# Second block's mixer: merge strips begun on linear attention's tiles, and the score maxima brought in as diagonal blocks

### Which function is being tuned?

```python
def attention_branch(q, k, v, gq, gk, cos, sin):
    ...
    def block(qblk):
        s = jnp.einsum('bkgqd,bksd->bkgqs', qblk, kh)
        p = jax.nn.softmax(s, axis=-1)
        return jnp.einsum('bkgqs,bksd->bkgqd', p.astype(vh.dtype), vh)
    ...
def mixer(z, w_in, gla_w2, gla_b2, gla_gn, q_norm, k_norm, w_pa, w_pb, b_merge, w_out, cos, sin):
    ...
    a = gla_branch(q_a, k_a, v_a, r_a, lr_f, lr_b, gla_w2, gla_b2, gla_gn)
    b = attention_branch(q_b, k_b, v_b, q_norm, k_norm, cos, sin)
    y = (jax.nn.sigmoid(g_a + b_merge[0]) * (a @ w_pa)
         + jax.nn.sigmoid(g_b + b_merge[1]) * (b @ w_pb))
    return y @ w_out
```

### What does the change do?

For the maxima, no rows are made. For each of the 40 steps VectorE multiplies the identity by the column of maxima, which gives a diagonal block of up to 128x128 in `NM`; three heads' worth of blocks are kept. `ON` is a full matrix of -1, so the same matmul adds minus the maximum of each column to every row of scores. The DMAs, `max_columns` and `max_rows` are gone. For the merge, TensorE computes the first halves (the `a` tiles) of strips 0 and 1 before the last values of attention and after them, and then their second halves, the last tile of strip 0 behind `ml2_ready` 4; the remaining six strips are as before. The projection's first strip waits for `yl` tile by tile, and its eight strips are unrolled. In `merge`, VectorE's `split_lo` comes ahead of the product except in the last round, where it comes last, and ScalarE's first gates no longer wait for `ml2_ready`.

```diff
-            def max_rows(h):
-                ...
-                for part in range(2):
-                    for t, (c0, n) in enumerate(TILES2):
-                        row, col = NM[part:part + 1, h % 2, c0:c0 + n], NC[0:n, h % 2, part, t:t + 1]
-                        sp.dma_start(row.bitcast(F32), col.bitcast(F32), allow_slow_non_contiguous=True).then_inc(nm_in, 16)
...
# ScalarE, merge
-                act.wait_ge(ml2_ready, at(4, 4))
                 for c in range(KT):
                     for g in range(2):
                         nc.scalar.activation(GT[:, 2 * c + g, :], GT[:, 2 * c + g, :], ACT.Tanh, scale=0.5,
                                              bias=gain(G_BM + 8 * g, c)).then_inc(gate_act, 1)
+                    if c == 0:
+                        act.wait_ge(ml2_ready, at(4, 4))
                     split_hi()
...
# VectorE
-            def max_columns(h):
-                ...
+            def max_block(s):
+                h, t = s // 5, s % 5
+                c0, nq = TILES2[t]
+                dve.wait_ge(s2_max, at(STEPS2, s + 1))
+                if h >= 3:
+                    dve.wait_ge(t2_full, at(STEPS2, 5 * (h - 2)))
+                nc.vector.tensor_scalar(NM[0:nq, h % 3, c0:c0 + nq], con[0:nq, K_ID:K_ID + nq], MX2[0:nq, h % 2, t:t + 1], None,
+                                        ALU.mult).then_inc(mxd_ready, 1)
...
# VectorE, attention2
                 for n in range(STEPS2 + 4):
                     if n + AHEAD < STEPS2:
                         maxima(n + AHEAD)
-                        if (n + AHEAD) % 5 == 4:
-                            max_columns((n + AHEAD) // 5)
+                    if n + AHEAD - 1 < STEPS2:
+                        max_block(n + AHEAD - 1)
...
# VectorE, merge
                          evacuated, ev)
+                    if c < KT - 1:
+                        split_lo()
                     link(nc.vector.tensor_tensor(T0[:, :], G0, G1, ALU.add), prod_ready, prod)
-                    split_lo()
                     dve.wait_ge(fh_ready, fhr.up())
                     link(nc.vector.scalar_tensor_tensor(yl[:, c, :], T0[:, :], 0.5, yh[:, c, :].bitcast(F32),
                                                         ALU.mult, ALU.subtract), ff_ready, ffr)
+                    if c == KT - 1:
+                        split_lo()
...
# GpSimd
-                link(nc.gpsimd.memset(ON[:, :].bitcast(F32), 0.0), pool_step, steps)
-                settle(pool)
-                nc.gpsimd.memset(ON[0:2, :].bitcast(F32), 1.0)
-                nc.gpsimd.memset(MX2[:, :, :], 0.0).then_inc(ones2_ready, 1)
+                nc.gpsimd.memset(ON[:, :].bitcast(F32), -1.0).then_inc(ones2_ready, 1)
...
# TensorE
+            def merge_tiles(k, bank, tiles):
+                p = (strip[0] + k) % 2
+                for t in tiles:
+                    w, v = whi[p][:, t * P:(t + 1) * P], wlo[p][:, t * P:(t + 1) * P]
+                    for x, (ww, part) in enumerate(((w, mh), (w, ml), (v, mh))):
+                        for b, t0, tn in halves(TALL):
+                            ins = mm(bank[:, b, 0:tn], ww, part[:, t, t0:t0 + tn], start=t % 4 == 0 and x == 0,
+                                     stop=t % 4 == 3 and x == 2)
+                return ins
+
+            def merge_first_half(k):
+                pe.wait_ge(hi_ready, hi.up())
+                pe.wait_ge(lo_ready, lo.up())
+                if k == 0:
+                    pe.wait_ge(gl_ready, at(4, 4))
+                    pe.wait_ge(s2_max, at(STEPS2, STEPS2))
+                merge_slots.append(next_slot())
+                merge_tiles(k, merge_slots[-1], range(4))
+
+            def merge_second_halves():
+                pe.wait_ge(ml2_ready, at(4, 3))
+                pe.wait_ge(on2_ready, at(HEADS2, HEADS2 - 1))
+                merge_tiles(0, M[:, 0:2, :], range(4, 7))
+                pe.wait_ge(ml2_ready, at(4, 4))
+                merge_tiles(0, M[:, 0:2, :], [7]).then_inc(strip_done, 1)
+                merge_tiles(1, M[:, 2:4, :], range(4, KT)).then_inc(strip_done, 1)
+                strip[0] += 2
...
# TensorE, attention2
                     if t == 0:
-                        pe.wait_ge(nm_in, at(160 * HEADS2, 160 * (h + 1)))
+                        pe.wait_ge(mxd_ready, at(STEPS2, 5 * (h + 1)))
...
                     if n < STEPS2:
                         scores_t(n)
+                    if n == STEPS2:
+                        merge_first_half(0)
                     if 0 <= n - 2:
                         values(n - 2)
-                pe.wait_ge(ml2_ready, at(4, 4))
+                merge_first_half(1)
+                merge_second_halves()
...
# TensorE, layer2
-                pe.wait_ge(gl_ready, at(4, 4))
-                for c in range(KT):
+                for c in range(2, KT):
                     multiply([([(k, mh, ml, k) for k in range(4)], next_slot(), TALL),
                               ([(k, mh, ml, k) for k in range(4, 8)], M[:, 2 * (c % 2):2 * (c % 2) + 2, :], TALL)])
-                pe.wait_ge(ff_ready, ffr.up(KT))
-                with loop(pe, KT // 2, [(hi, 2), (lo, 2), (ev, 2)]):
-                    for _ in range(2):
-                        project(TALL, yh, yl)
+                merged = lambda: pe.wait_ge(ff_ready, ffr.up())
+                for c in range(KT):
+                    multiply([([(k, yh, yl, k) for k in range(KT)], next_slot(), TALL)], per_tile=None if c else merged)
```

More of the change, by code:

```diff
@@ L264, in build @@
                 KL = sb("k_lo_twice", [P, 2, TALL], F32R, cc)
-                ON = sb("ones_rows", [P, P], F32R, cc)
+                ON = sb("minus_ones", [P, P], F32R, cc)
                 MX2 = sb("maxima2", [P, 2, 5], F32, cc)
-                NC = sb("max_columns", [P, 2, 2, 5], F32R, cc)
-                NM = sb("max_rows", [P, 2, TALL], F32R, cc)
+                NM = sb("max_blocks", [P, 3, TALL], F32R, cc)
                 VH = sb("v_ones_hi", [P, 5, 2, P], F32R, cc)
@@ L378, in build @@
         kk_ready, kl_ready = sem("kk_ready"), sem("kl_ready")
-        s2_full, s2_max, mxh_ready, mxn_ready, nm_in = sem("s2_full"), sem("s2_max"), sem("mxh_ready"), sem("mxn_ready"), sem("nm_in")
+        s2_full, s2_max, mxd_ready = sem("s2_full"), sem("s2_max"), sem("mxd_ready")
         t2_full, p2_ready, phi_ready, plo_ready, pv2_done = (sem("t2_full"), sem("p2_ready"), sem("phi_ready"),
@@ L606, in _ @@
                 strips(first, IN2, w0 - first)
-                for h in range(HEADS2):
-                    max_rows(h)
                 strips(first + IN2, MERGE2 + KT, w0 - first)
@@ L2125, in mixer2 @@
                 strip_out(GT[:, 8, :])
-                dve.wait_ge(ones2_ready, at(2, 1))
+                dve.wait_ge(go_full, at(4, 4))
                 maxima(0)
@@ L2145, in mixer2 @@
                 maxima(4)
-                max_columns(0)
+                dve.wait_ge(ones2_ready, at(2, 2))
+                for s in range(4):
+                    max_block(s)
                 split_lo()
@@ L2150, in mixer2 @@
                 maxima(5)
+                max_block(4)
                 split_lo()
@@ L2153, in mixer2 @@
                 maxima(6)
+                max_block(5)
                 split_lo()
@@ L2161, in mixer2 @@
                 maxima(7)
+                max_block(6)
                 split_lo()
@@ L2183, in out @@
                                             ALU.mult).then_inc(on2_ready, 1)
+                link(nc.vector.tensor_scalar(par[:, G_BM:G_BM + 16], par[:, G_BM:G_BM + 16], 0.5, None, ALU.mult), half_bias, hb)
                 for n in range(STEPS2 + 4):
@@ L2196, in merge @@
                 dve.wait_ge(ml2_ready, at(4, 4))
-                link(nc.vector.tensor_scalar(par[:, G_BM:G_BM + 16], par[:, G_BM:G_BM + 16], 0.5, None, ALU.mult), half_bias, hb)
                 for c in range(KT):
@@ L3207, in mixer2 @@
                 all_evacuated()
+            merge_slots = []
+            def merge_tiles(k, bank, tiles):
[23 more added lines that the diff above has]
+                strip[0] += 2
             def attention2():
+                assert slot[0] % 2 == 0
                 pe.wait_ge(g_ln, at(4, 4))
@@ L3221, in scores_t @@
                     if t == 0:
-                        pe.wait_ge(nm_in, at(160 * HEADS2, 160 * (h + 1)))
+                        pe.wait_ge(mxd_ready, at(STEPS2, 5 * (h + 1)))
                     for a in range(2):
-                        ins = mm(acc[1][0:nk, a, 0:HALF], ON[:, 0:nk], NM[:, h % 2, HALF * a:HALF * a + HALF],
+                        ins = mm(acc[1][0:nk, a, 0:HALF], ON[:, 0:nk], NM[:, h % 3, HALF * a:HALF * a + HALF],
                                  start=False, stop=True)
```

### What does the profiler show before the change?

How to read it: one execution, slowest core, us unless ns; L and a number is a source line. 1 busy time by engine, 2 the same in 40 slices (tenths; PEclk the granted TensorE clock), 3 DMA queues, 4 the chain that set the end, 5 groups by cost and what they waited for, 6 DMA issues and landing times.

```text
span 3912.5 us, 64051 instructions
## 1 busy us (share of the span) xinstructions
PE 3724.2 (95%) x24602; PEld 3372.3 (86%) x24602; DVE 2452.9 (63%) x3356; ACT 1571.6 (40%) x2691; POOL 803.7 (21%) x715
## 2 busy tenths in 40 slices
PE   8989999998999999999998989999999999898998
PEld 5767887685788799999988989999999998898998
DVE  4657763675775486664355586778666435558667
ACT  3534332353433254453133354455445313335444
POOL 1111110020111053310003053325331000305332
PEclk9999999998999999999899999999999989999999
DMA  3112233111223222332110222332233211022233
GB/s 112 49 60 75 96 98 108 60 49 60 86 91 102 97 82 97 98 100 65 49 60 12 81 84 98 103 103 82 97 99 99 67 44 60 12 81 87 96 99 103
DMA packets 125503, 313.31 MB, mean 80 GB/s; under 512 B 49376, under 2 KB 49504, under 8 KB 124992
## 3 DMA queue, kind: packets, MB, share of 16 engines
q1 hardware_dynamic: 124688, 304.68, 24.2%
q0 software_dynamic: 560, 5.09, 0.4%
HBM read 307.48 MB, written 2.10 MB: 79 GB/s over the span
## 4 chain that ended last, share of the span: by engine, by line
PE 84%; issue 6%; DVE 5%; ACT 2%; SPq 2%; POOL 2%; DMA 1%; DVEq 0%; POOLq 0%; ACTq 0%
PE acc L2464 35%; PE misc L2909 21%; PE acc L2930 13%; PE acc L2554 4%; SPq L574 2%; PE acc L2888 1%; PE misc L2464 1%; DVE t_lo L1774 1%; PE misc L2483 1%; PE misc L3088 1%; POOL probs_hi L2286 1%; DMA max_rows<-max_columns 1%; PE acc L2537 1%; PE misc L3063 1%; PE misc L3077 1%
## 5 line engine op out<-in xcount | busy, mean ns | idle before, releaser
L637 ACT CAST w_hi<-stage 128x1024 fp32r<-128x1024 f32 x312 | 325.6, 1045 | 888.8 <-PE acc L2464 731.2
L2464 PE MATMUL acc<-x_hi,w_hi 128*128 128x264 f32 (+1 forms) x2144 | 600.8, 333 | 40.8 <-DVE w_lo L1329 10.4
L2464 PE MATMUL acc<-x_lo,w_hi 128*128 128x264 f32 (+1 forms) x2144 | 593.2, 330 | 0.0
L2464 PE MATMUL acc<-x_hi,w_lo 128*128 128x264 f32 (+1 forms) x2144 | 591.6, 329 | 0.0
L1329 DVE TENSOR_TENSOR w_lo<-stage,w_hi 128x1024 fp32r<-128x1024 f32 x312 | 422.9, 1356 | 214.3 <-ACT w_hi L637 205.1
L1759 DVE TENSOR_TENSOR w_lo<-stage,w_hi 128x512 fp32r<-128x512 f32 (+1 forms) x432 | 368.7, 856 | 160.0 <-ACT w_hi L960 156.4
L2464 PEld LDWEIGHTS acc<-x_hi,w_hi 128*128 128x128 f32 x2144 | 368.6, 195 | 91.2 <-issue 22.3
L960 ACT CAST w_hi<-stage 128x512 fp32r<-128x512 f32 (+1 forms) x432 | 261.1, 605 | 345.1 <-PE acc L2930 293.7
L2464 PEld LDWEIGHTS acc<-x_lo,w_hi 128*128 128x128 f32 x2144 | 367.5, 194 | 33.2
L2464 PEld LDWEIGHTS acc<-x_hi,w_lo 128*128 128x128 f32 x2144 | 367.6, 194 | 32.9
L2909 PE MATMUL misc<-t_hi,w_hi 128*128 128x264 f32 x1280 | 366.2, 286 | 0.0
(11 more groups left out here) (381 smaller groups left out, 8059.2 us busy)
## 6 DMA issues: line engine op xcount, KB each, us to landing
stage<-weights SPq DMA_DIRECT2D x568, 512.0 KB, 3.3
rotary_decay<-tables POOLq DMA_DIRECT2D x2, 2048.0 KB, 8.6
x<-x_in SPq DMA_DIRECT2D x4, 512.0 KB, 7.7
lse_rows<-lse_columns SPq DMA_DIRECT2D x128, 0.5 KB, 2.0
max_rows<-max_columns SPq DMA_DIRECT2D x128, 0.5 KB, 2.0
out<-x SPq DMA_DIRECT2D x8, 256.0 KB, 2.1
rotary_masks<-tables SPq DMA_DIRECT2D x2, 784.0 KB, 4.4
params<-params SPq DMA_DIRECT2D x2, 279.0 KB, 3.8
```

The costliest lines, as they stand in the source:

```text
L637: nc.scalar.copy(whi[p][:, :], stage[p][:, :]).then_inc(hi_ready, 1)
L2464: ins = mm(ps[:, b, 0:tn], ww, act_[:, kt, t0:t0 + tn], start=start and n == 0 and q == 0, stop=stop and n == last and q == 2)
```

### How long did it take before?

| | before |
|---|---|
| median of 3 runs | 3914.06 us (3913.98 to 3914.77) |
| the profiled execution | 3914.62 us, its span 3912.5 us |
| TensorE busy | 3724.2 us (95%) |
| VectorE busy | 2452.9 us (63%) |
| ScalarE busy | 1571.6 us (40%) |
| GpSimd busy | 803.7 us (21%) |
| chain that ended last: TensorE's share | 84% |
| mean granted TensorE clock | 0.973 |

### Did it help?

Change in run time: -1.0%.

| | before | after |
|---|---|---|
| median | 3914.02 us (3913.62 to 3914.77, 4 runs) | 3868.9 us (3866.79 to 3874.06, 4 runs) |
| the profiled execution, its span | 3914.62 us, 3912.5 us | 3868.80 us, 3867.0 us |
| TensorE busy | 3724.2 us (95%) | 3706.8 us (96%) |
| VectorE busy | 2452.9 us | 2460.2 us |
| mean granted clock | 0.973 | 0.979 |

The ratio is 0.9898, 95% interval 0.9885 to 0.9911: 45.1 us faster. The time forecast was 3876 us with 3868 to 3888 as its range.

A forecast was written before the change was run, and what follows sets the result against it. TensorE sets the pace in the second block's attention, busy 18.5 of 20 us. Savings of 4.9 + 7.3 + 7.3 - 0.4 = 19.1 us per layer, 38 us in all, gave 3876 us, range 3868 to 3888.

The forecast's parts named there:

- three seams: Per layer of the second block's attention: DMA waits for maxima 4.9 us, attention's end 7.3 us, projection 7.3 us.
- the half clock: TensorE's slow matmuls after waits, 0.22 us each instead of 0.12; some 2.5 us lost at attention's end and at the projection.
- Maxima by diagonal blocks: In attention, blocks made three steps ahead need no DMA and remove six waits for rows of maxima, 4.9 us per layer.
- The way to end slower: VectorE's chain of maxima and lower parts paces every step, 0.6 us more on each of 80: 3952 us; slower, chance 0.02.
- Attention's start: VectorE's added operations where TensorE waits for maxima at the start of attention: 0.4 us taken off the gain per layer.
- First halves of two merge strips under the last head's chain: At attention's end, two first halves and three second-half tiles cover the chain, even 2 us later: 7.3 us per layer.
- The projection's first strip tile by tile: At the projection, a wait per tile lets seven tiles (5.1 us) run ahead of the last: 7.3 us per layer.
- The sum of the seams: Over the rewritten attention, merge and projection: 4.9 + 7.3 + 7.3 - 0.4 = 19.1 us per layer, 38 us in all.
- The step that failed: Outside the rewritten stretch the prediction gave no term; it said only that the work itself stays, through the same matmuls.

### Why was the prediction right, and where it was off?

The forecast was 38 us from three seams; the measurement was 45.1 us (3914.02 to 3868.9 us, ratio 0.9898, 0.9885 to 0.9911), at the fast edge of the range of 3868 to 3888 us. **The main cause is that TensorE no longer stands still at three places of each softmax attention layer of the second block, and no longer runs slowly behind two of them**: from the first scores of the attention loop to the statistics after the projection, TensorE took 201.65 and 202.09 us before and 181.63 and 181.56 us after, 40.5 us in all, and 181.57 and 181.56 us in a second profile. Its idle time there fell from 20.5 to 6.6 us per layer, and the rest is the half clock (a granted clock of 0.50). The other 4.6 us are not the mechanism's: that the median stayed 0.9 us inside the range is luck, and one of its four runs, 3866.79 us, lay outside.

- **Maxima by diagonal blocks.** It was said that the DMA of the rows cost TensorE 4.9 us per layer, that a block made by VectorE three steps ahead costs none, and that VectorE had room. It held: in layer 0 the steps up to the last scores took 5.1 us less (82.04 to 76.93 us), TensorE's idle time in them went from 5.1 to 0.4 us, no wait for a DMA is left in them, and VectorE went from 14.35 to 17.30 us busy of 20 without holding TensorE up. With the blocks alone in the old kernel the whole attention and projection took 10.5 us less over two layers, 9.0 us of it idle time. The way to end slower, VectorE becoming the pacer, fell with that.
- **Attention's start.** It was put at 0.4 us more, since VectorE's extra operations lie ahead of the maxima TensorE waits for. It measured 0.41 us (4.13 to 4.54 us) and 0.40 us. Half of it is the blocks: with them alone it was 0.2 us (4.33 us). The other half is an operation that the change moved there from the merge, the halving of the gates' biases, 0.17 us long and right before the maxima, which the forecast's reason did not name.
- **First halves of two merge strips under the last head's chain.** The forecast: 7.3 us per layer, of them 4.85 us idle and 2.5 us half clock, with the chain 2 us late. After the change the chain ran 2.0 us late behind the first half but ended 0.8 us before the tile that needs it. With all merge strips put back behind the last head, the layers took 6.7 us more each, 13.4 us in all: 4.8 us idle, with the wait of 4.15 us back, and 1.9 us for a half clock that lasted 3.6 us.
- **The projection's first strip tile by tile.** The forecast: 7.3 us per layer. With the wait for all lower parts of the merged tiles (`y_lo`) put back, the rest of the change staying, the layers took 6.5 and 6.4 us more; the wait was 3.88 us, and the half clock lasted from 2185.32 to 2190.77 us. The 0.87 us that this wait is short of the old 4.75 us have two parts. VectorE's weight split, which the change also put behind the last `y_lo`, is 0.34 us: from the product to `y_lo` it took 1.89 us before and takes 1.55 us now. The other 0.53 us lie between the end of `y_lo` and TensorE's first matmul, 0.59 us before and 0.06 us now; before, instructions that set up a loop ran in between. So unrolling that loop seems to be worth 0.5 us per layer, a part of the gain and not the main one; no run changed it by itself.
- **The sum of the seams.** 38 us were forecast, 40.5 us came. Per layer the idle time was forecast at 4.9 + 0.69 + 4.15 + 4.75 - 0.4 = 14.1 us and fell by 13.8 and 13.9 us. The term that was too small is the half clock: 2 x 2.5 = 5.0 us were forecast, and TensorE's busy time for the same matmuls fell by 6.2 and 6.7 us. By the forecast's own reading 5.6 us at the half clock behind the projection's wait cost 2.8 us and not 2.5; and in layer 1 the old kernel ran at the half clock for another 3.4 us within the attention's steps (3399.25 to 3402.67 us, granted clock 0.50), right behind a wait of 1.7 us for the rows of maxima. The three parts put in or taken back one by one (10.5, 13.4, 12.9 us) give 36.8 us. Of the 3.7 us that are missing, 1.7 us are the split's place and the loop, the moved operation at attention's start takes back 0.4 us, and 2.4 us are half clock, which is not the same each time: behind the same wait of 4.15 us it lasted 5.7 and 4.65 us in the two layers of the kernel before, 3.7 us with the blocks alone and 3.6 us with only the merge put back.
- **The step that failed** is the silent one, that all that the change leaves alone keeps its time. The linear attention of layer 1 took 254.16 us before and 248.15 us after with TensorE's instructions unchanged; nothing in the forecast allowed for that. It is no part of the gain that can be counted on: the changed kernel run again took 254.25 us there and 3874.90 us in all, and against a profile of the kernel before that took as long in its linear attention (254.17 and 254.31 us) the change was worth 40.4 us. What remains open is why the granted clock differs there, and whether the shorter time comes more often after the change.

The traces show matmuls of 264 columns starting 0.22 us apart behind a wait of 3.88 to 4.75 us, at a granted clock of 0.50, and 0.12 us apart after that, at 1.00. The Trainium skill's page "TensorE: Matmul & The Clock Gate" (Part 1) lists two states of the array's clock for this, 1.2 GHz when it has been idle and 2.4 GHz after activity. The traces agree at the seams. In linear attention they do not, and the measurement decides: there the granted clock was 0.50 with TensorE busy 6.82 of 6.82 us (3117.94 to 3124.76 us of the changed kernel's first profile).

The Trainium skill's page "DMA: Bandwidth & Descriptors" (the anatomy of one DMA, by GpSimd's path) puts a fixed cost of about 2.0 us on each transfer, most of it for its completion. The trace of the kernel before agrees for SyncE's small ones: a row of maxima landed 2.0 us after its issue in the median (1.7 to 3.0 us). Ten of them per head, each holding the queue for 0.60 us in the median, are why the rows came late: for the last head of layer 0 the columns were ready at 2121.63 us, the tenth transfer was issued by 2128.04 us, the last row landed at 2129.46 us, and TensorE, which had waited 1.6 us for it, went on at 2129.50 us.

### What carries over to other kernels?

Where a matmul accumulates two inputs that are ready at different times, issue the tiles of the early one under the chain that makes the late one, and wait per tile where the last tile alone is late: what is won is the hole and half of the half-clock time behind it (with the merge strips alone put back, 4.8 us of idle time and 1.9 us of half clock per layer). A column that has to be added to rows of a matmul's output can go through a diagonal block and a full matrix of ones (here -1, for minus the maximum), which needs no turned copy, if VectorE has the 0.2 to 0.3 us per block to spare. Before a gain is put down to an edit, compare the stretches whose instructions it left alone: here they held 6 of 45 us.

### What did the runs show of the hardware?

The granted clock fell while TensorE was never idle. In linear attention of layer 1 it went to half speed in the middle of a series of 32 small matmuls (64 columns each), and then the two profiles of the changed kernel parted: the first got the full clock back some 3 us earlier and kept it for 68 us, the second lost it again 17 us after it had it back. The second course is also that of layer 0 in both profiles, and of both layers in the two profiles of the kernel before. Stretches of 4 us of the first profile, then the same of the second:

```profile
3116.21:3120.21 4.00, 4.00 (x30) 3.85 (x30) 0.77 (x2) 0.00 (x0) 0.00 (x0) 0.72 0.02 4
3124.21:3128.21 4.00, 4.00 (x32) 4.00 (x32) 1.12 (x2) 0.00 (x0) 0.00 (x0) 0.93 0.39 131
3144.21:3148.21 4.00, 4.00 (x34) 4.00 (x34) 3.21 (x5) 0.00 (x0) 0.00 (x0) 1.00 0.17 55
```

```profile
3116.51:3120.51 4.00, 4.00 (x28) 3.85 (x28) 0.61 (x2) 0.00 (x0) 0.00 (x0) 0.66 0.00 0
3124.51:3128.51 4.00, 4.00 (x21) 4.00 (x21) 1.54 (x3) 0.00 (x0) 0.00 (x0) 0.56 0.40 131
3144.51:3148.51 4.00, 4.00 (x22) 3.88 (x22) 1.71 (x3) 0.00 (x0) 0.00 (x0) 0.58 0.00 0
```

TensorE is busy 4.00 of 4 us in all six. The work in flight just before the fall, from the second profile's timeline:

```profile
3115.13 4.67 PE L3080 MATMUL misc<-q_decayed,va_raw 64*128 64x64 f32 x32
```

What decides between the two courses was not tried.
